# Two raw value chunks in the places of split units through attention, and two value units split ahead

### What does this kernel compute?

```python
def mla_mixer(x, w_in, q_norm, kv_norm, w_uq, w_ukv, w_o):
    h = x @ w_in
    cq, ckv, k_rope = h[..., :512], h[..., 512:1024], h[..., 1024:]
    cq, ckv = rms_norm(cq, q_norm), rms_norm(ckv, kv_norm)
    q = (cq @ w_uq).reshape(B, S, 16, 128 + 64)
    kv = (ckv @ w_ukv).reshape(B, S, 16, 128 + 128)      # keys and values from the latents
    ...
    o = causal_softmax_attention(q, k, v, (128 + 64) ** -0.5)
    return o.reshape(B, S, 16 * 128) @ w_o

h = layer_norm(ALPHA * h + mla_mixer(h, ...), ln_g[0], ln_b[0])
h = layer_norm(ALPHA * h + square(relu(h @ w1)) @ w2, ln_g[1], ln_b[1])
```

### What was edited?

Chunks `C_UV + 1` and `C_UV + 2` are now both loaded into places of `parts` (1 and 2), where they stay raw through attention; units `u` and `u + 1` alone are split before the value product, into places 3 and 0. Unit `u + 2` moves from the middle of attention to after it, into the place that `u` leaves. Units `u + 4` and `u + 7` are written where the two raw chunks were, each after a wait on VectorE's subtraction for the chunk's second unit.

```diff
--- before.py
+++ after.py
@@ -56,10 +56,11 @@
 N_CHUNKS = C_DOWN + N_DOWN
 SLOTS = 9
 PARTS = 4
-GUEST, GUEST_PART, HELD = C_UV + 1, 2, C_WO + 3
-ORDER = [n for n in range(N_CHUNKS) if n not in (GUEST, HELD)]
-ORDER.insert(ORDER.index(C_UV + 11) + 1, GUEST)
-ORDER.insert(ORDER.index(C_WO + 14) + 1, HELD)
+GUESTS, GUEST_PARTS, HELD = (C_UV + 1, C_UV + 2), (1, 2), C_WO + 3
+ORDER = [n for n in range(N_CHUNKS) if n not in GUESTS and n != HELD]
+ORDER.insert(ORDER.index(C_UV + 12) + 1, GUESTS[0])
+ORDER.insert(ORDER.index(GUESTS[0]) + 1, GUESTS[1])
+ORDER.insert(ORDER.index(C_WO + 15) + 1, HELD)
 
 K_ORDER = (0, 1, 2, 3, 8, 9, 10, 11, 4, 5, 6, 7, 12, 13, 14, 15)
 GROUPS = (3, 2, 1, 0)
@@ -248,9 +249,10 @@
 
 
         scored_at, headed_at, projected_at = C_UV, C_WO + 1, C_UP + 1
-        held_place, guest_place = SLOTS, SLOTS + 1
+        held_place, guest_places = SLOTS, (SLOTS + 1, SLOTS + 2)
         spares = ((area_k, (attended, 8), N_CHUNKS, C_UV),
-                  (area_parts + 8 * KB * GUEST_PART, (used, 2 * C_UV), N_CHUNKS, C_UV),
+                  (area_parts + 8 * KB * GUEST_PARTS[0], (used, 2 * C_UV), N_CHUNKS, C_UV),
+                  (area_parts + 8 * KB * GUEST_PARTS[1], (used, 2 * C_UV), N_CHUNKS, C_UV),
                   (area_t + 10 * KB, (used, 2 * C_UV), C_UV - 1, N_CHUNKS),
 
                   (area_k + 24 * KB, (scored, 2), scored_at, C_UP - 1),
@@ -266,7 +268,7 @@
                   (area_q + 24 * KB, (used, 2 * C_WO), headed_at, C_UP + 48),
                   (area_t + 2 * KB, (used, 2 * C_UP), projected_at, N_CHUNKS),
                   (area_own, (used, 2 * C_UP), projected_at, N_CHUNKS))
-        places = take_turns(ORDER, SLOTS, [(after, until) for _, _, after, until in spares], {HELD: held_place, GUEST: guest_place})
+        places = take_turns(ORDER, SLOTS, [(after, until) for _, _, after, until in spares], {HELD: held_place, **dict(zip(GUESTS, guest_places))})
         spare_raw = [at(f"spare{i}", offset, [P, CHUNK]) for i, (offset, _, _, _) in enumerate(spares)]
         raw_loaded = [sem(f"raw_loaded{b}") for b in range(SLOTS + len(spares))]
 
@@ -284,7 +286,8 @@
                  (area_q + 8 * KB, queries_end), (area_q + 16 * KB, queries_end), (area_q + 24 * KB, queries_end))
         split_to_parts = [u for u in range(2 * N_CHUNKS) if u not in (UNIT_OF["x", 0], UNIT_OF["x", 1])]
         unit_places = take_turns(split_to_parts, PARTS, [(-PARTS, until - 2) for _, until in early],
-                                 {**{UNIT_OF[name]: b for name, b in LATE_PLACES.items()}, 2 * C_UV + 3: 3, 2 * C_UV + 4: 0, 2 * C_UV + 5: GUEST_PART})
+                                 {**{UNIT_OF[name]: b for name, b in LATE_PLACES.items()}, 2 * C_UV + 2: 3, 2 * C_UV + 3: 0,
+                                  2 * C_UV + 4: GUEST_PARTS[0], 2 * C_UV + 5: 3, 2 * C_UV + 6: 0, 2 * C_UV + 7: GUEST_PARTS[1]})
         for i in range(2):
             unit_places[UNIT_OF["x", i]] = (None, None)
         early_parts = [at(f"early_parts{i}", offset, [P, 2, UNIT], f32r) for i, (offset, _) in enumerate(early)]
@@ -382,9 +385,12 @@
                     if before is not None:
 
                         act.wait_ge(used, before + 1)
-                    if u == 2 * C_UV + 5:
+                    if u == 2 * C_UV + 4:
 
                         act.wait_ge(lo_made, 2 * C_UV + 4)
+                    if u == 2 * C_UV + 7:
+
+                        act.wait_ge(lo_made, 2 * C_UV + 6)
                     landed_cols, high, _ = columns_of(u)
                     act.activation(high, landed_cols, ACT.Copy).then_inc(hi_made, 1)
 
@@ -562,7 +568,6 @@
             exp_scores(2)
             keep_probs(1)
             exp_scores(3)
-            split(2 * C_UV + 2)
             keep_probs(2)
             keep_latents(0, 0)
             keep_latents(0, 1)
@@ -585,7 +590,7 @@
                 act.activation(o_t[:, 4 * g:4 * g + 4, 0, :], bank[:, g % 2, 0:4 * OWN].rearrange("p (h n) -> p h n", h=4), ACT.Copy).then_inc(o_hi, 1)
 
             u = 2 * C_UV
-            split(u + 3)
+            split(u + 2, u + 3)
             for g in range(4):
                 split(u + 2 * g + 4)
                 if g < 3:
```

### Where does the old version spend its time?

The page is one execution under the profiler, slowest core; times in us unless marked ns, Lnnn a source line. Parts: engine busy times, 40 slices in busy tenths (PEclk is TensorE's granted clock), DMA queues, the critical chain, the costliest instruction groups (busy, mean ns, idle before and its releaser), DMA issues.

```text
span 574.7 us, 6153 instructions; the slowest of 8 cores (569.2 to 574.7 us)
## 1 busy us (share of the span) xinstructions
PE 495.7 (86%) x2178; PEld 355.4 (62%) x2178; DVE 473.4 (82%) x542; ACT 420.7 (73%) x541; POOL 1.2 (0%) x6
## 2 busy tenths in 40 slices
PE   5999999999998759999999999889787778778773
PEld 4868887789975546666667675556444544445441
DVE  3578866875799979999999999886777788778776
ACT  3568777844898779899898988777575676657662
POOL 0000000000000000000000000000000000000000
PEclk9999999999999969999999999997999899998998
DMA  8999999758999989999999999999999999999991
GB/s 244 340 339 344 337 339 340 226 171 242 283 302 332 343 294 303 342 342 346 342 347 307 340 348 348 342 346 310 338 346 340 344 349 315 339 346 340 344 310 39
DMA packets 25670, 180.89 MB, mean 315 GB/s; under 512 B 2852, under 2 KB 2852, under 8 KB 4136
## 3 DMA queue, kind: packets, MB, share of 16 engines
q1 hardware_dynamic: 25640, 180.50, 94.1%
HBM read 179.97 MB, written 0.52 MB: 314 GB/s over the span
## 4 chain that ended last, share of the span: by engine, by line
DMA 43%; DVE 34%; PE 14%; ACT 5%; issue 3%; SPq 1%; ACTq 0%
DVE parts L723 27%; DMA raw<-w_down 23%; DMA spare<-w_down 12%; DMA raw<-w_uq 4%; DMA raw<-w_q 4%; PE bank L1084 2%; ACT parts L389 2%; PE bank L1068 2%; PE bank L1057 1%; PE bank L1059 1%; PE bank L1058 1%; PE bank L1069 1%; DVE relu_sq L1011 1%; DVE hid_t L1015 1%; PE bank L1076 1%
## 5 line engine op out<-in xcount | busy, mean ns | idle before, releaser
L723 DVE TENSOR_TENSOR parts<-raw,parts 128x1024 fp32r<-128x1024 f32 x200 | 235.8, 1220 | 44.3 <-ACT parts L389 43.8
L389 ACT ACTIVATE parts<-raw 128x1024 fp32r<-128x1024 f32 x200 | 202.1, 1051 | 55.8 <-DMA raw<-w_down 40.2
L1068 PE MATMUL bank<-parts,hid_t 128*128 128x512 f32 x256 | 116.2, 454 | 39.6 <-DVE parts L723 39.3
L723 DVE TENSOR_TENSOR parts<-spare,parts 128x1024 fp32r<-128x1024 f32 x114 | 133.6, 1217 | 17.0 <-ACT parts L389 17.0
L389 ACT ACTIVATE parts<-spare 128x1024 fp32r<-128x1024 f32 x114 | 114.7, 1050 | 26.8 <-DMA spare<-w_down 19.5
L1068 PE MATMUL bank<-parts,h_t 128*128 128x512 f32 x256 | 111.7, 436 | 10.2 <-DVE parts L723 7.7
L1068 PEld LDWEIGHTS bank<-parts,hid_t 128*128 128x128 f32 x256 | 50.0, 195 | 90.5 <-DVE parts L723 70.9
L1069 PE MATMUL bank<-parts,hid_t 128*128 128x512 f32 x256 | 104.1, 406 | 0.0
L1069 PE MATMUL bank<-parts,h_t 128*128 128x512 f32 x256 | 102.1, 399 | 0.0
L1068 PEld LDWEIGHTS bank<-parts,h_t 128*128 128x128 f32 x256 | 48.8, 191 | 47.5 <-DVE parts L723 24.8
L1069 PEld LDWEIGHTS bank<-parts,hid_t 128*128 128x128 f32 x256 | 50.4, 197 | 7.0
(11 more groups left out here) (177 smaller groups left out, 513.3 us busy)
## 6 DMA issues: line engine op xcount, KB each, us to landing
raw<-w_down SPq DMA_DIRECT2D x41, 1024.0 KB, 33.7
raw<-w_up SPq DMA_DIRECT2D x38, 1024.0 KB, 19.7
spare<-w_up SPq DMA_DIRECT2D x26, 1024.0 KB, 18.6
spare<-w_down SPq DMA_DIRECT2D x22, 1024.0 KB, 33.4
raw<-w_o SPq DMA_DIRECT2D x8, 1024.0 KB, 16.6
spare<-w_o SPq DMA_DIRECT2D x8, 1024.0 KB, 7.5
raw<-w_kv SPq DMA_DIRECT2D x6, 1024.0 KB, 24.6
raw<-w_uq SPq DMA_DIRECT2D x6, 1024.0 KB, 23.9
```

Of the source, the lines that this page charges most:

```text
L389: act.activation(high, landed_cols, ACT.Copy).then_inc(hi_made, 1)
L723: dve.tensor_tensor(low, landed_cols, high.bitcast(f32), ALU.subtract).then_inc(lo_made, 1)
L1068: pe.matmul(bank[:, b, :], left(x[:, k, :, :]), hi(u)[:, cols], start=start and i == 0, stop=False, skip_group_check=True)
```

### How long did it take before?

| what | value |
|---|---|
| time, median of 3 runs (lowest to highest) | 579.32 us (579.23 to 579.48) |
| profiled execution, its own time | 576.44 us |
| its span on the slowest core (all cores) | 574.7 us (569.2 to 574.7) |
| busy: TensorE, VectorE, ScalarE | 495.7, 473.4, 420.7 us |
| moved by DMA over the span | 180.89 MB, mean 315 GB/s |
| chain that ended last: DMA, VectorE, TensorE, ScalarE | 43%, 34%, 14%, 5% |
| DMA share and rate, 220 to 240, 240 to 260, 260 to 300 us | 1.00, 1.00, 1.00; 324, 350, 344 GB/s |
| DMA share and rate, 300 to 400, 400 to 500 us | 1.00, 1.00; 335, 338 GB/s |

### What did the forecast say?

The prediction took ScalarE, then VectorE, to be nearly full up to 200 us, and the DMA to be full from the layer norm to the end: 579.3 + 2.4 - 0.2 for slack = 581.5 us, range 579.8 to 583.2.

### Did it help?

Change in run time: +0.81%.

The changed kernel takes 584.28 us (median of five runs) where the kernel before takes 579.23 us beside it: 5.05 us more by the medians, a ratio of 1.0081, 95% interval 1.0065 to 1.0097. It is slower. Runs in which the cores of a die showed a lower clock and took longer, as one of these five did at 598.15 us, are left out of every ratio. Its profiled execution took 584.48 us, with a span of 582.7 us on the slowest core (575.5 to 582.7 over the eight). The profiled execution of before, 576.44 us, lay under its median, so the two spans differ by more than the times do.

A forecast was written before the change was run, and what follows sets the result against it.

The forecast's parts named there:

- the early megabyte: One more 1 MB chunk loaded during attention, about 3.1 us of transfer at 340 GB/s, given back at the layer norm.
- 0.2 us of slack: Taken off the 2.4 us by which the layer norm, and the end with it, was to come later.
- the lateness of the norm: Layer norm about 2.4 us late, since ScalarE, then VectorE, are nearly full until 200 us and nothing catches up.
- what is loaded by then is set by the number of places: At the layer norm, places fill and the DMA stalls; how early the chunk came does not count.
- the split unit moved out of attention: One split fewer in attention, where ScalarE then idles 3.21 us before its next copy: nothing gained.
- ScalarE's head rows: Right after attention, they start 2.4 us late, behind the splits of u + 4 and u + 5; TensorE waits for them.
- The strongest way to the other side: If transfers between 155 and 200 us feed splits just in time, the DMA saves 3.1 us: about 576.2 us.

### Why was the prediction wrong?

The prediction had the end move later by 2.2 us: the splits of the value weights wait after attention and bring the layer norm 2.4 us late, the early megabyte is given back there, less 0.2 us of slack. The measured step is 5.05 us. The direction came out, and so did the lateness of the norm; one step of the sum failed, one term may be a little small, and the megabyte was given back elsewhere than predicted.

What failed: "what is loaded by then is set by the number of places" was taken to mean that the number stays the same. The rule held and the number did not. Taking the second guest chunk (the second raw chunk kept through attention) out of its old turn put the loads behind it one earlier in the order. So `w_up` chunk 4 met a tie between two places to load into, a standing slot and the spare place at the start of the query area; the slot won, the place's term ran out at the next load, and it stayed empty. Only 15 chunks of `w_up` were issued, instead of 16, before the first load that had to wait for a `w_up` chunk to be split. So the DMA ran dry at the norm one chunk sooner: in the mean of the eight cores 6.85 MB moved between 200 and 225 us, against 7.61 before and 7.78 with that place given back to the changed kernel. Giving it back took the cost from 0.91% to 0.52% on one chip, 2.3 us (from 0.81% to 0.54%, with overlapping intervals, in the first comparison); with the place alone taken from the kernel before, it became 0.61% slower, 3.5 us. The diff had this in it: the order and the places are computed from the lines that it changes, and they were not followed past the value chunks.

What held, and its size: the split unit moved out of attention gained nothing (an idle time of 3.21 us became 4.15), ScalarE's head rows came 2.35 us late against the 2.4 predicted, TensorE waited 1.1 us for a split unit (before, not at all) and 1.5 us for the head rows (before, 0.5), and the norm came about 2.36 us late on every core. With the value splits after attention alone (the late splits) and the loads as before, the kernel took 581.21 us against 578.16, 0.53% or 3.1 us, interval 2.0 to 4.2. That interval holds the predicted 2.2 us; whether a little more than the lateness itself is lost is open, and no run shows the 0.2 us that the sum took off for slack.

The extra megabyte was worth nothing measurable, as predicted, but it was not given back at the norm. It landed, 1.05 to 1.15 MB more by 150 us. But a raw chunk in a split place leaves no load slot behind when it is split, so no load was issued from 144.98 to 157.60 us, the DMA moved 126 GB/s between 150 and 160 us where it had moved 281, and by 200 us the gain was gone. The changed kernel with its place back (0.54% and 0.52% over the kernel before) and the kernel with the late splits alone (0.53%) cost the same within intervals of about 0.2% to either side. The first has the megabyte and the deep hole (121 GB/s between 150 and 160 us), the other no extra megabyte and a shallower one (211 GB/s). The strongest way to the other side, 3.1 us won by the early chunk, did not come about: the places, not the DMA's head start, decide what is loaded by the end of the norm.

The main cause of the outcome, then, is that fewer bytes are in when the layer norm is over, from two sides. One place fewer is there to load into, which costs 0.61% alone and 0.39% on top of the late splits. Its stall is at the norm: in the mean of the eight cores the DMA stood idle for 4.1 us between 205 and 220 us, and for 1.7 us with the place given back. And the value splits after attention cost 0.53% alone. They bring the norm 2.36 us later, and they also make the next load after attention wait 9.07 us instead of 6.64. The idle time of the DMA that they add lies there, 4.2 us between 150 and 165 us against 1.8 before, while the stall at the norm stayed at 2.1 us. No run separates the late norm from the late loads. What speaks for the norm is that the DMA still had 1.7 to 2.1 us of idle time there in which late loads could have been made up.

The two sides together, without the second guest chunk, cost 1.09% (0.78% to 1.40%) and moved 32.99 MB between 100 and 225 us, and the changed kernel 32.97, against 34.93 before. At 339 GB/s, the rate of the changed kernel between 300 and 400 us, the missing 1.96 MB are 5.8 us, somewhat over the 5.05 us measured. The separate costs add to 1.14%, and in the changed kernel they came out at 0.91% and 0.81%; whether part of the one hides in the other is within the intervals and stays open.

The Trainium skill's "Perfetto Trace Analysis", section Optimization Strategy, has one find the gaps on the engine that should be saturated, name the semaphore that ends them, and think of a lack of on-chip memory for the next tile where the same gap repeats. The gap at the norm comes only once, and the trace shows that cause for it: the DMA share falls to 0.49 between 210 and 215 us, and the load that ends the gap waits for a split to free its place. The Trainium skill's "DMA: Bandwidth & Descriptors", section Specifications, puts the limit of the main memory at about 358 GB/s for each core; here a core that had loads issued moved 339 GB/s between 300 and 400 us, a little under it.

### What carries over to other kernels?

Where places are dealt out by a program, print the deal before and after a change of order and compare it to the end, above all for places with a term: an index moved by one can drop one without a word. Time won for a transfer ahead of a stall that is set by full buffers was lost here by the time the stall ended (32.97 and 32.99 MB with and without the extra chunk); look first at the number of places and at the moment at which the stall ends. A buffer that doubles as a place for loads gives no slot back when its data is used, so ask which load was going to take that slot next.

### What was not expected of the hardware?

The interval from the end of attention to the norm is the same within 0.06 us on all eight cores of the five kernels looked at (58.33 to 58.39 us with the old splits, 60.70 to 60.76 with the late ones), while attention itself ends between 144.21 and 147.22 us on the cores of one execution of the kernel before. Two chips differ by 0.9% on the same program (578.16 and 583.63 us, medians of eleven runs each), as much as the whole change moves it, so only ratios on one chip could separate costs of 0.4 and 0.5%.
